# Output product in fp32 inside the second attention, an earlier bias line, other ring places

## The diff under test

The output product uses the raw fp32 weights: eight groups of four matmuls (half of the inputs, token tile, half of the columns), six of them inside the second attention, in place of 96 matmuls on parts behind it. Its inputs are scaled in place, its sums of squares are made in three pieces, and each residual addition follows its group. The second attention keeps its scores in two banks, so a step's scores wait for the exponentials of the step before. The bias line is made behind the first column block and sent before the third. The first stage's loads get other ring places and another order, the conditioning products move with them, and the step-size constants of the S5 mixer are made inside the attention. In the shared attention routine of the later stage the next scores come before the spread. The diff, cut:

```diff
@@ -173,23 +173,22 @@
     load("w_in", 1, to=1)
     high_in("w_in", 1, 3)
     load("w_in", 1, to=2)
-    load("qkvb", 2, to=4)
     high_in("w_in", 2, 0)
+    load("ada", 2, to=4)
+    load("qkvb", 1, to=1)
+    load("qkvb", 1, to=3)
+    load("ada", 1, to=0)
+    load("ada", 1, to=2)
+    load("w_o", 2, to=4)
     load("ada", 1, to=1)
     load("ada", 1, to=3)
     load("ada", 1, to=2)
+    load("ada", 1, to=3)
     load("ada", 1, to=0)
-    load("ada", 1, to=3)
-    load("w_o", 1, apart=True, to=4)
-    load("ada", 1, to=2)
-    load("w_o", 1, apart=True, to=0)
-    load("ada", 1, to=3)
-    load("ada", 1, to=2)
-    load("ada", 1, to=3)
+    load("ada", 1, to=1)
     load("ada", 1, to=2)
     load("expert", 2, NE, to=4)
     load("ada", 1, to=3)
-    load("ada", 1, to=2)
     load("expert", 4, NE, to=0)
     load("s5", 2, apart=True, to=4)
...
@@ -217,7 +216,7 @@
     if name == "qkvb":
         return "qkv_mm", 4 * (i + 1)
     if name == "w_o":
-        return "wo_mm", 4 + 2 * (i + 1)
+        return "wo_mm", 7 + i
     if name == "expert":
         return "expert_mm", SLOTS * (NE - 1) + i + 1
...
@@ -768,6 +762,8 @@
                 for c in range(NC):
                     last = mm(ps[:, 4 + t, :], HT[:, c, t * P:t * P + P], wz[:, c, :], c == 0, c == 7)
                 last.then_inc(S("z_mm"), 1)
+            pe.wait_ge(S("line_loaded"), 32)
+            mm(ps[0:AH, 6, 0:LINE], rb[:, :], K("onehot", BUCKETS + 1), True, True).then_inc(S("line_mm"), 1)
             for n in (1, 2):
...
                             last = mm(ps[:, 2 * (n - 1) + t, 0:w], l[:, c, a], r[:, c, :], c + j == 0,
                                       c == NC - 1 and j == 2)
                     last.then_inc(S("z_mm"), 1)
-                if n == 1:
-                    pe.wait_ge(S("params"), 16 * N_PARAMS)
-                    mm(ps[0:AH, 6, 0:LINE], rb[:, :], K("onehot", BUCKETS + 1), True, True
-                       ).then_inc(S("line_mm"), 1)
             ada_product(0)
...
@@ -855,8 +846,11 @@
                 if 1 <= s <= 4:
                     pe.wait_ge(S("max_ready"), s)
+                elif 5 <= s < 8:
+                    pe.wait_ge(S("exp_done"), 4 * s)
                 for h in range(4 * (s % 2), 4 * (s % 2) + 4):
-                    o = score_a(h) if u < 2 else score(h, n)
+                    o = score_a(h) if u < 4 else score(h, n)
...
-            def attention(first, last_, between):
+            def attention(first, last_):
                 scores(first)
                 scores(first + 1)
                 for s in range(first, last_):
                     turn_probs(2 * s)
                     turn_probs(2 * s + 1)
+                    if s + 2 < last_:
+                        scores(s + 2)
                     spread(s)
-                    if s + 2 < last_:
-                        scores(s + 2)
-                    between(s)
                     pe.wait_ge(S("r_copied"), s + 1)
                     outputs(2 * s)
                     outputs(2 * s + 1)
...
-            for g in range(4):
-                heads_turn(g)
+            def wo_group(g):
+                half, t, n = g // 4, g // 2 % 2, g % 2
+                b = 2 + n if g < 6 else n
+                w = filled("w_o", n).rearrange("p (c n) -> p c n", c=NC)
+                pe.wait_ge(S("o_scaled"), 1 if g < 4 else g // 2)
+                if 2 <= g < 6:
+                    pe.wait_ge(S("xa_added"), g - 1)
+                for c in range(4 * half, 4 * half + 4):
+                    last = mm(ps[:, b, :], oT[:, c, t * P:t * P + P], w[:, c, :], c == 4 * half, c == 4 * half + 3)
+                last.then_inc(S("wo_mm"), 1)
+            def square_sums(m, b):
+                for t in range(NT):
+                    last = mm(ps[:, b, t:t + 1], sqs[:, m, t * P:t * P + P], K("ones")[:, 0:1], True, True)
+                last.then_inc(S("line_mm"), 1)
+            heads_turn(0)
+            heads_turn(1)
             ada_product(2)
+            heads_turn(2)
+            heads_turn(3)
             ada_product(3)
+            ada_product(4)
             for g in range(4, 8):
                 heads_turn(g)
+            pe.wait_ge(S("sq_summed"), 1)
+            pe.wait_ge(S("o_copied"), 4)
+            square_sums(0, 6)
+            ada_product(5)
             pe.wait_ge(S("qb_copied"), 4)
             pe.wait_ge(S("kb_copied"), 4)
-            def ada_between(s):
+            scores(4)
+            wo_group(0)
+            for s in range(4, 8):
+                turn_probs(2 * s)
+                turn_probs(2 * s + 1)
                 if s == 4:
-                    ada_product(4)
+                    pe.wait_ge(S("qkv_var"), 3)
+                spread(s)
+                if s < 7:
+                    scores(s + 1)
+                    wo_group(s - 3)
+                else:
+                    wo_group(4)
+                    wo_group(5)
                 if s == 5:
-                    ada_product(5)
-                if s == 7:
                     ada_turn(0)
-            attention(4, 8, ada_between)
-            def wo_rows(half):
-                for n in range(2):
-                    wh, wl = (ringr[:, s, :].rearrange("p (c n) -> p c n", c=NC)
-                              for s in (high_slot["w_o", n], slot_of["w_o", n]))
-                    for t in range(NT):
-                        i = 2 * n + t
-                        if half and i == 2:
...
-                        if t == 0:
-                            pe.wait_ge(S("row_w_low"), 4 + 2 * half + n + 1)
-                        for c in range(4 * half, 4 * half + 4):
-                            a = slice(t * P, t * P + P)
-                            for j, (l, r) in enumerate(((XNr, wh), (XNr, wl), (wol, wh))):
...
-            pe.wait_ge(S("row_low"), 3)
-            wo_rows(0)
+                pe.wait_ge(S("r_copied"), s + 1)
+                outputs(2 * s)
+                outputs(2 * s + 1)
+            ada_product(6)
+            wo_group(6)
+            pe.wait_ge(S("sq_summed"), 3)
+            pe.wait_ge(S("pt_copied"), 16)
+            square_sums(1, 4)
+            wo_group(7)
+            turn(0, X, (4, 5, 6, 2), "x_added")
             ada_product(7)
-            pe.wait_ge(S("row_low"), 4)
-            wo_rows(1)
-            for n in (8, 9):
-                ada_product(n)
-            turn(0, X, (1, 2, 3, 4), "x_added")
             ht_ready(0)
             for t in range(NT):
                 for c in range(NC):
...
             own = Chain(act, "act_own")
             act.dma_start(kc[:, 0:IDENT], cons[:, 0:IDENT]).then_inc(S("ident_loaded"), 16)
             act.dma_start(pc[:, :], cols).then_inc(S("cols_loaded"), 16)
-            act.dma_start(kc[:, IDENT:], cons[:, IDENT:]).then_inc(S("params"), 16)
+            act.dma_start(rb[:, :], relb).then_inc(S("line_loaded"), 16)
+            act.dma_start(kc[:, IDENT:], cons[:, IDENT:]).then_inc(S("line_loaded"), 16)
             act.dma_start(pr[:, :], rows.partition_broadcast(P)).then_inc(S("params"), 16)
...
                 act.activation((Ro if s < 8 else Rf)[:, s % 2, :], ps[:, 6, 2 * P:4 * P], ACT.Copy
                                ).then_inc(S("r_copied"), 1)
...
-                for c in range(4 * half, 4 * half + 4):
-                    last = act.activation(XNr[:, c, :], oT[:, c, :], ACT.Copy, scale=C("outg", c))
-                last.then_inc(S("row_high"), 1)
-            def o_squares(half):
-                act.wait_ge(S("o_copied"), 4 * half + 4)
-                act.activation(sq[half][:, :, :], oT[:, 4 * half:4 * half + 4, :], ACT.Square
-                               ).then_inc(S("sq_ready"), 1)
+            def o_squares(k, c, a):
+                act.activation(sq[:, :, a], oT[:, c:c + 4, a], ACT.Square).then_inc(S("sq_ready"), 1)
+            def o_scaled(k, c, a):
+                act.wait_ge(S("sq_ready"), k + 1)
+                for i in range(c, c + 4):
+                    last = act.activation(oT[:, i, a], oT[:, i, a], ACT.Copy, scale=C("outg", i))
+                last.then_inc(S("o_scaled"), 1)
             def win_high(n, half):
...
                     win_high(2, 0)
                     win_high(2, 1)
-                if n == 1:
+                if n == 0:
                     act.wait_ge(S("line_mm"), 1)
                     act.activation(lineS[:, 0:LINE], ps[0:AH, 6, 0:LINE], ACT.Copy).then_inc(S("line_copied"), 1)
                     act.wait_ge(S("line_copied"), 1)
                     act.dma_start(line_dram[:, 0:LINE], lineS[:, 0:LINE]).then_inc(S("line_written"), 16)
-            act.wait_ge(S("line_written"), 16)
-            act.dma_start(Lb[:, :, :], bass.AP(line_dram.tensor, 0, [[1, P], [BANK, AH], [1, 384]])
-                          ).then_inc(S("line_spread"), 16)
+                if n == 1:
+                    act.wait_ge(S("line_written"), 16)
+                    act.dma_start(Lb[:, :, :], bass.AP(line_dram.tensor, 0, [[1, P], [BANK, AH], [1, 384]])
```

(215 more changed lines are left out.)

40 lines of the change are left out of this document (12 added, 28 removed).

## The computation

```python
def first_block(x, ...):
    h = rms_norm(x, ln1_g)
    z = h @ w_in
    q_a, k_a, v_a, c_q, c_kv, k_rope = jnp.split(z, offsets, axis=-1)
    q_a = rms_norm(q_a.reshape(bsz, seq, A_HEADS, A_HEAD_DIM), a_q_norm_g)
    k_a = rms_norm(k_a.reshape(bsz, seq, A_KV_HEADS, A_HEAD_DIM), a_k_norm_g)
    o_a = window_gqa(q_a, k_a, v_a, rel_bias, a_sink)           # scores + rel_bias[t5_bucket(rel)]
    o_b = latent_attention(c_q, c_kv, k_rope, ..., w_qb, ..., w_kvb, ...)
    o = jnp.concatenate([rms_norm(o_a, out_a_g), rms_norm(o_b, out_b_g)], axis=-1)
    x = x + o @ w_o
    h2 = rms_norm(x, ln2_g)
    return x + expert_choice_ffn(h2, w_router, w_gate, w_up, w_down)   # 16 experts

def second_block(x, c, ...):       # two layers: S5 mixer, then forgetting attention, each with a gated FFN
    for i in range(2):
        shift, scale, gate = split(silu(c) @ ada_w[i, 0] + ada_b[i, 0], 3)
        h = h + gate * mixer(rmsnorm(h) * (1 + scale) + shift)
        shift, scale, gate = split(silu(c) @ ada_w[i, 1] + ada_b[i, 1], 3)
        h = h + gate * conv_ffn(rmsnorm(h) * (1 + scale) + shift)
    return rmsnorm(h, final_g)
```

## Where the time went without the edit

| what | before |
|---|---|
| time, median of three | 1463.71 us |
| profiled execution: its own time, its span | 1468.09 us, 1466.3 us |
| busy over the span: TensorE, VectorE, ScalarE, GpSimd | 1234.1, 674.2, 469.4, 268.3 us |
| transfers over the span | 369.62 MB, mean 252 GB/s |
| end of the latent norms on VectorE ahead of the first scores | 56.64 us |
| one conditioning product (16 matmuls) ahead of those scores | 1.92 us |
| TensorE busy 130 to 175 us, granted clock | 37.06 of 45 us, 0.77 |
| transfers 130 to 175 us, and 175 to 205 us | 143 and 412 GB/s |

### Profiler output for the unedited kernel

The page is one execution under the profiler, slowest core; times in us unless marked ns, Lnnn a source line. Parts: engine busy times, 40 slices in busy tenths (PEclk is TensorE's granted clock), DMA queues, the critical chain, the costliest instruction groups (busy, mean ns, idle before and its releaser), DMA issues.

```text
span 1466.3 us, 21959 instructions
## 1 busy us (share of the span) xinstructions
PE 1234.1 (84%) x8778; PEld 885.7 (60%) x8778; DVE 674.2 (46%) x1164; ACT 469.4 (32%) x680; POOL 268.3 (18%) x289
## 2 busy tenths in 40 slices
PE   7597878887978788876985868999969988799997
PEld 4454654332423343324853857999959766799995
DVE  2476661121212111214246646776762355576676
ACT  4265142111101111114332415443444343443442
POOL 0000058513113033031313410000015430000000
PEclk9798879788789877986998988999989979899998
DMA  6736498999999999997584122544443400354541
GB/s 238 315 107 239 164 428 366 428 429 429 428 428 429 429 428 428 429 428 312 236 334 178 59 86 108 211 182 173 185 172 115 173 30 20 127 212 181 201 176 43
DMA packets 36000, 369.62 MB, mean 252 GB/s; under 512 B 4069, under 2 KB 5614, under 8 KB 12270
## 3 DMA queue, kind: packets, MB, share of 16 engines
q1 hardware_dynamic: 33552, 364.66, 61.3%
q10 hardware_dynamic: 2398, 4.27, 0.8%
HBM read 367.84 MB, written 1.06 MB: 252 GB/s over the span
## 4 chain that ended last, share of the span: by engine, by line
PE 55%; DMA 28%; DVE 7%; ACT 4%; POOL 3%; issue 3%; DVEq 0%; SPq 0%; ACTq 0%; POOLq 0%
PE ps L652 53%; DMA ring<-in_w_up 23%; DMA W<-bias_line 1%; ACT ring_parts L491 1%; PE ps L667 1%; DMA ring<-in_w_in 1%; DMA ring<-in_w_o 1%; DVE W L2445 1%; DMA ring<-in_s_out 1%; DMA ring<-in_ada_w 1%; DMA ring<-in_fox_in 1%; DVE XH L2049 1%; DVE ring_parts L2191 0%; ACT XH L1363 0%; POOL ring_parts L499 0%
## 5 line engine op out<-in xcount | busy, mean ns | idle before, releaser
L652 PE MATMUL ps<-W_parts 128*128 128x256 f32 (+1 forms) x2672 | 392.0, 310 | 9.1 <-DVE W_parts L1942 3.3
L652 PEld LDWEIGHTS ps<-W_parts 128*128 128x128 f32 x2672 | 364.2, 194 | 35.5 <-issue 11.0
L652 PE MATMUL ps<-ring,W 128*32 128x512 f32 (+2 forms) x1576 | 238.4, 722 | 69.9 <-DMA ring<-in_w_up 39.4
L652 PEld LDWEIGHTS ps<-ring,W 128*32 128x32 f32 (+1 forms) x1576 | 59.4, 129 | 224.8 <-issue 156.8
L652 PE MATMUL ps<-W 128*32 128x64 f32 (+7 forms) x1696 | 144.7, 308 | 52.9 <-DVE W L2453 24.7
L499 POOL TENSOR_TENSOR ring_parts<-ring,ring_parts 128x2048 fp32r<-128x2048 f32 x18 | 98.0, 5453 | 366.5 <-ACT ring_parts L491 329.3
L652 PEld LDWEIGHTS ps<-W 128*32 128x32 f32 (+5 forms) x1696 | 92.3, 164 | 109.4 <-issue 96.6
L2479 DVE TENSOR_TENSOR W_parts<-ring,W_parts 128x2048 fp32r<-128x2048 f32 x44 | 100.9, 2293 | 29.7 <-ACT W_parts L1648 29.7
L652 PE MATMUL ps<-XH_parts,ring_parts 128*128 128x256 f32 x512 | 96.3, 291 | 8.8 <-issue 5.1
L652 PEld LDWEIGHTS ps<-kc,W 128*128 128x128 f32 x648 | 89.4, 223 | 13.4 <-issue 7.1
L2360 DVE COPY W<-ps 128x1024 f32<-128x1024 f32 x16 | 19.6, 1225 | 165.4 <-PE ps L652 165.4
(11 more groups left out here) (372 smaller groups left out, 1403.8 us busy)
## 6 DMA issues: line engine op xcount, KB each, us to landing
ring<-in_w_gate SPq DMA_DIRECT2D x32, 2048.0 KB, 21.7
ring<-in_w_up SPq DMA_DIRECT2D x32, 2048.0 KB, 26.6
ring<-in_w_down SPq DMA_DIRECT2D x32, 2048.0 KB, 23.0
ring<-in_ada_w SPq DMA_DIRECT2D x24, 2048.0 KB, 9.6
ring<-in_up SPq DMA_DIRECT2D x44, 1024.0 KB, 5.5
ring<-in_dn SPq DMA_DIRECT2D x44, 512.0 KB, 3.2
ring<-in_fox_in SPq DMA_DIRECT2D x6, 2048.0 KB, 7.9
ring<-in_w_in SPq DMA_DIRECT2D x2, 2048.0 KB, 13.6
```

Source lines behind the costliest of these rows:

```text
L652: return pe.matmul(o, l, r, start=a, stop=z_, skip_group_check=True, **kw)
```

## A guess before measuring

TensorE's order and waits were taken to bound the time up to the experts, the ring's transfers from there. Savings of 11 + 3 + 20 - 2 = 32 us gave 1432 us, between 1421 and 1445.

## Measured

Faster: a run takes 1.2% less time than it did.

The changed kernel takes 1446.67 us (median of four, 1443.58 to 1453.92) against 1463.72 us: ratio 0.9876, 95% interval 0.9847 to 0.9905, so about 18 us faster (the medians differ by 17.05). The forecast was 1432 us, between 1421 and 1445.

A forecast was written before the change was run, and what follows sets the result against it.

The forecast's parts named there:

- the time saved ahead of the experts reaches the end: Stages before the experts: what they save should come off the end nearly whole, with nothing later needing to get faster.
- The step that missed most: Bias line's spread before the window attention: sent about 9 us earlier, it lands near 58; 11 us off.
- The second missed step: Second attention: output-weight split and its waits leave, against shorter lookahead, six product groups and two conditioning products; 3 us earlier.
- The case that the prediction set against itself: Second attention serial, fp32 groups at half clock, expert loads staying where they were: about 1470 us; chance of slower 0.03.
- The tail from the last outputs to the feature turn: Between second attention and routing: 32.6 us falls to about 12, with groups at 2.1 us each; 20 us less.
- The 2 us counted for the conditioning products moved behind the turn: Behind the feature turn: conditioning products moved there were to cost about 2 us.

## Afterwards

### Why the prediction was right in direction and wrong in size

The time came down because most of the output product left the chain behind the second attention. Before, 32.6 us lay between the last outputs and the feature turn ahead of the routing; after, 10.1 us. Six of eight fp32 groups, 21.7 us of TensorE work, run inside the attention. With those groups and their additions put behind it the kernel took 1468.0 us, ratio 1.0041 to the kernel before, against 1446.7 us with them inside. The gain is the place. The work itself grew: eight groups of 3.6 us are about 29 us, where 32 triples of part products at 0.70 us were about 22.

The groups cost nothing there for two reasons. The attention takes 39.8 us with them and without. Without them TensorE idles for 13.6 of these us, with them for 1.4, so about 12 us of the groups' 21.4 us of busy time fill idle time. The other 9 us or so are made up by the rest of TensorE's work there: it takes about 17 us in place of 26.2, at a granted clock of 1.00 in place of 0.68.

That the time saved ahead of the experts reaches the end was right: turn, first expert product and first load behind the experts moved by 21.3, 21.2 and 21.9 us, and in a kernel that saved 31.5 us at the first expert product (next point) the median fell by 29.8 us.

The step that missed most is the bias line: its spread over the partitions, sent earlier, was to bring the first scores of the window attention 11 us forward. It brought 1.95 us (69.50 to 67.55). Two errors lie in it. The spread was to be issued 9 us earlier with less ring traffic beside it; it was issued 6.9 us earlier, since the line's copy waits on ScalarE behind a weight load and its split until 38.4 us and the 16 KB write takes 5.1 us. And there was more traffic, not less: the new order lets the first two conditioning loads go at 29 us, ahead of the latent weights, and two more conditioning loads and one of the output weights go at 50 to 52 us, beside the spread. The ring moved 8.16 MB while the spread was under way (4.72 MB before), and the transfer engines are 96% busy from 40 to 70 us (87% before). The spread took 23.3 us in place of 18.4. With the line's move alone undone it took 21.6 us and the first scores came at 71.8, so the move gained 4.2 us and the new order of loads took 2.3 us of that away. With the loads from the third conditioning load on held until the line had landed, the spread took 11.7 us beside 2.25 MB on the ring. The first scores started at 55.5 in place of 67.6, the first expert product 10.3 us earlier, and the kernel took 1434.1 us, 12.6 us less, for two added lines. So about the 11 us of the step were there to be had, with the ring held.

The spread moves in packets of 1.5 KB (1.59 MB in 1056) and the ring in packets of 12.6 KB (14.62 MB in 1164), on two queues. The Trainium skill, page "DMA: Bandwidth & Descriptors", section "Queues, rings and completion order", says that each transfer engine takes turns between its queues packet by packet. By that rule the queue of small packets loses most while big ones are ready; the trace agrees in direction, 1.57 MB in 23.3 us (67 GB/s) beside a full ring and in 11.7 us (134 GB/s) with later loads held. That the turns go packet by packet no run here shows.

The second missed step is the second, latent attention, which was to end 3 us earlier in all for its part: the stretch from the window attention's first scores to the last latent outputs became 3.2 us longer (85.55 to 88.77 us). Of these, 1.95 us lie ahead of the second attention's first scores, where five conditioning products stand in place of three, and 1.27 us inside it. Taking the split of the output weights out was counted; that two score banks in place of four would leave each step to wait was only set against it as a shorter lookahead. The middle steps came out at 8.64 us each. Less work for TensorE hardly shortens the stretch from scores to last outputs: without any group it is 39.8 us, with half of each group's products left out 38.2, with whole groups 39.8. The outputs of a step wait for a ScalarE copy behind the next step's exponentials, up to 3.8 us without groups and 0.3 us with them. How much of the steps without groups is that wait and how much the lower clock (0.68 of full in place of 1.00) wasn't taken apart; score banks in larger number were not tried. The case that the prediction set against itself, a serial attention with the groups at half clock and about 1470 us, came true in its first half alone: the groups ran at a granted clock of 1.00.

The tail from the last outputs to the feature turn was forecast as about 12 us and is 10.1, though a group was sized at 2.1 us and takes 3.6: of the first block's matmuls 32 records were read as 32 products and are 16. Two groups behind the attention cost 3 us more than counted, but the root and the additions beside them hid better. That the two errors offset each other was luck. The first would have mattered more had the six other groups been on the chain. The Trainium skill, page "FP8 and Floating Point Precision", section "TensorE Precision Notes", says that a true fp32 product takes four passes of the array. The trace agrees: 0.90 us a product at full clock, 3.9 times the 0.233 us of one part product of the same shape.

The 2 us counted for the conditioning products moved behind the turn were not lost: from the turn to the first expert product it is 34.6 us before and after. They fit beside the routing, whose chain, mainly on ScalarE and VectorE, takes 22.8 us before and 23.4 after from the turn to the matmuls that follow it.

In sum, at the first expert product: 21.2 us in place of 32. The line is short by 9.1 us, the attention by 6.2, and the tail and the moved products give about 4.5 more than counted. The rest between 21.2 and the 18 us by the ratio lies within what executions of one kernel differ by; the direction, a gain clear of noise, stood.

### What to carry to other kernels

Where an engine waits for a small transfer beside bulk loads, hold the bulk loads that aren't needed yet with one wait on their queue, before moving the small transfer earlier: here the wait brought the first scores 12 us forward, where the earlier issue had brought 4. Matrix work behind a serial stage can be free inside it even when it gets more expensive itself; here the stage took 39.8 us with it and without. Measure the stage with the work taken out before pricing it. Count products, not records, before taking a mean from a group.

### What was not expected of the hardware

Where TensorE had less to do in the second attention it was granted less clock: 38.36 of 39.8 us busy went with 1.00, 31.70 of 38.2 us (half groups) with 0.91, and 26.21 of 39.8 us (no groups) with 0.68, a mix of 2.4 and 1.2 GHz. The 16 output matmuls of a step took 1.09 us each time in the first, and 1.97 or 1.98 us in three of four steps in the last. In these three the emptier stretch had the lower clock, and the work that was left in it took longer.

Executions of the changed kernel spread by 10 us, and those of three of its variants (ring loads held, the line's move undone, the groups behind the attention) by 8 to 11 us each. The profiled run after shows one source, in the S5 stage behind the experts: busy time and granted clock of one stretch of 10 us there.

```profile
738.00:748.00 10.00, 9.61 (x93) 4.78 (x96) 2.22 (x4) 1.55 (x3) 0.00 (x0) 0.50 0.04 16
```

At 0.50 of full a conditioning product takes 3.64 us, against 1.92 us in that stage before. From the first load of the S5 mixer's `s_glu` weights to the second this execution takes 29.9 us, the kernel before and the three variants 21.9 each. From the first `s_glu` load to the first `fox_out` load it takes 412.4 us, the kernel before 405.5, and the three variants 405.9 to 406.6. What made the clock fall there stays open.
